# Five prompt segments of 128, 128, 256, 256, 256 tokens instead of four of 256, with separately scheduled row streams

**Profile.** One profiled execution on the slowest core, in us unless ns is written; L12 is line 12 of the kernel. 1 busy time (PEld: TensorE's weight loads), 2 busy tenths in 40 slices (PEclk: granted clock), 3 DMA queues, 4 the chain that ended last, 5 costly groups with the idle time before them and its releaser, 6 DMA issues. The chain is left out here.

```text
span 4199.6 us, 48966 instructions
## 1 busy us (share of the span) xinstructions
PE 2858.0 (68%) x18591; PEld 1580.0 (38%) x18591; DVE 2419.6 (58%) x5633; ACT 671.8 (16%) x1913; POOL 2387.5 (57%) x2194
## 2 busy tenths in 40 slices
PE   7887376787746777768567777667545666675566
PEld 5666354445413343446134343344112222330011
DVE  3427977565864555667855555569745465673311
ACT  3331122220011122101012222101011111000000
POOL 0001366665455665675765665665666776676764
PEclk9988677888977787879788987789767767687788
DMA  3125688889788988899998897998999999999997
GB/s 110 69 67 208 226 303 312 313 332 385 288 324 317 347 289 315 331 374 351 352 371 304 336 339 285 338 374 313 373 378 356 360 383 359 388 373 349 370 365 297
DMA packets 371523, 1325.36 MB, mean 316 GB/s; under 512 B 40188, under 2 KB 75416, under 8 KB 360152
## 3 DMA queue, kind: packets, MB, share of 16 engines
q0 software_dynamic: 314576, 1145.45, 72.7%
q1 hardware_dynamic: 56712, 176.79, 11.2%
HBM read 1310.53 MB, written 11.29 MB: 315 GB/s over the span
## 5 line engine op out<-in xcount | busy, mean ns | idle before, releaser
L752 POOL DMA_INDIRECT ring_u<-in_peer_u,idx x1088 | 1222.6, 1124 | 1088.3 <-DVE gates L1703 396.0
L1460 DVE CUSTOM_DVE_ANT_0 ring_u<-ring_u,h 128x1024 f32<-128x1024 f32 x1088 | 1294.2, 1224 | 568.3 <-DMA ring_u<-in_peer_u,idx 447.3
L752 POOL DMA_INDIRECT ring_v<-in_peer_v,idx_t x1042 | 1114.2, 1069 | 686.5 <-PE pacc L1110 347.9
L1110 PE MATMUL pacc<-ring_v,spread_w 128*32 128x512 f32 x4168 | 1029.2, 737 | 470.6 <-DMA ring_v<-in_peer_v,idx_t 343.0
L1110 PEld LDWEIGHTS pacc<-ring_v,spread_w 128*32 128x32 f32 x4168 | 170.5, 121 | 1050.5 <-DMA ring_v<-in_peer_v,idx_t 686.3
L1085 PE MATMUL pm<-arena 64*64 64x64 f32 (+1 forms) x6256 | 375.8, 257 | 273.8 <-issue 147.1
L1071 PE MATMUL pm<-hT,wts 128*128 128x256 f32 (+2 forms) x2656 | 544.9, 365 | 25.1 <-issue 14.0
L1071 PEld LDWEIGHTS pm<-hT,wts 128*128 128x128 f32 x2656 | 465.0, 208 | 144.6 <-issue 78.0
L1085 PEld LDWEIGHTS pm<-arena 64*64 64x64 f32 x6256 | 295.5, 157 | 434.7 <-issue 251.2
L1071 PE MATMUL pm<-wts,hT 128*128 128x384 f32 (+1 forms) x576 | 201.3, 504 | 7.5 <-DMA wts<-in_sets 7.4
L1071 PE MATMUL pm<-wts,mixT 128*128 128x128 f32 (+1 forms) x1152 | 148.2, 283 | 13.1 <-DVEq L541 5.1
(11 more groups left out here) (223 smaller groups left out, 2708.2 us busy)
## 6 DMA issues: line engine op xcount, KB each, us to landing
wts<-in_sets SPq DMA_DIRECT2D x82, 1536.0 KB
ring_u<-in_peer_u,idx POOLq DMA_INDIRECT x1088
ring_v<-in_peer_v,idx_t POOLq DMA_INDIRECT x1042
wts<-in_sets SPq DMA_DIRECT2D x11, 1024.0 KB
arena<-in_subkeys SPq DMA_DIRECT2D x5, 1024.0 KB
arena<-in_x_prompt SPq DMA_DIRECT2D x8, 512.0 KB
out<-arena SPq DMA_DIRECT2D x64, 64.0 KB
out<-h POOLq DMA_DIRECT2D x8, 512.0 KB
```

What stands on the lines that cost most here:

```text
L752: pool.indirect_dma_start(out=out, out_offset=None, in_=table, in_offset=bass.IndirectOffsetOnAxis(ap=index.bitcast(U32), axis=0)).then_in ...
L1110: x = pe.matmul(pacc[out, c, :], spread_w[:, blocks % 2, quad, place % EIGHTH, :], row[:, c * 512:(c + 1) * 512], start=(place == 0), stop ...
L1460: v.tensor_tensor_reduce(ring_u[:, row, :], ring_u[:, row, :], h1[:, g % 4, :], 1.0, 0.0, ALU.mult, ALU.add, dots[:, slot:slot + 1]).then_ ...
```

**Old kernel.**

| quantity | value |
|---|---|
| time, median of 3 runs | 4201.76 us (lowest 4198.4) |
| the profiled execution, its own time | 4201.42 us |
| its span in the profile | 4199.6 us |
| busy: PE / PEld / DVE / ACT / POOL | 68% / 38% / 58% / 16% / 57% |
| indirect transfers, first / second table | 1088 / 1088 |
| moved by DMA | 1325.36 MB, mean 316 GB/s |

**Task.**

```python
def _peer(h, wq, subkeys, u_tab, v_tab):
    ...
        idx = jnp.take_along_axis(cidx, sel, axis=-1)
        gate = jax.nn.softmax(top, axis=-1)
        u = jnp.take(u_tab, idx, axis=0).astype(f32)
        act = jax.nn.gelu(jnp.einsum('thed,td->the', u, xb.astype(f32)), approximate=False)
        vv = jnp.take(v_tab, idx, axis=0).astype(f32)
        return jnp.einsum('the,thed->td', gate * act, vv).astype(xb.dtype)
```

**Patch.** The first prompt segment of 256 tokens becomes two of 128, so that there are six segments and still nine tiles; the two-pass close of the first segment goes. Rounds that tie first-table rows of a tile to second-table rows of the tile before it are replaced by a table (`ROUNDS`): for each segment, a list of (share of the mixing, first-table rows, second-table rows). Opening and closing a tile's rows become separate steps for each table. The other engines' `open` and `close` code is split in the same way.

```diff
-        self.first_tile = n * NT
+        self.first_tile = first_tile
         self.pos = (SEQ if sample else start)
-        self.passes = [[t] for t in range(self.tiles)] if n == 0 else [list(range(self.tiles))]
+        self.passes = [list(range(self.tiles))]
-SEGMENTS = [Segment(i, False, i * SEG, SEG) for i in range(SEQ // SEG)] + [Segment(SEQ // SEG, True, 0, DEC)]
+SEGMENTS = [Segment(0, False, 0, P, 0), Segment(1, False, P, P, 1), Segment(2, False, SEG, SEG, 2), Segment(3, False, 2 * SEG, SEG, 4),
+            Segment(4, False, 3 * SEG, SEG, 6), Segment(5, True, 0, DEC, 8)]
...
-    if len(s.passes) == 1:
-        return [("project", s, 0), ("norm", s, 0), ("query", s, 0)] + [("topk", s, t) for t in range(s.tiles)], []
-    return ([("project", s, 0), ("norm", s, 0), ("query", s, 0), ("project", s, 1), ("topk", s, 0)],
-            [("norm", s, 1), ("query", s, 1), ("topk", s, 1)])
+    return [("project", s, 0), ("norm", s, 0), ("query", s, 0)] + [("topk", s, t) for t in range(s.tiles)]
...
-FIRST_ROUND = 0.42
...
+def u_rows(g, lo=0.0, hi=1.0):
+
+    n = u_pieces(g)
+    out = [("u", g, (q, part)) for q in range(round(lo * n), round(hi * n)) for part in range(2)]
+    return [("u_open", g, None)] * (lo == 0) + out + [("u_close", g, None)] * (hi == 1)
+
+
+def v_rows(g, lo=0.0, hi=1.0):
+
+    n = v_pieces(g)
+    out = [("v", g, (q, c)) for q in range(round(lo * n), round(hi * n)) for c in range(2)]
+    return [("v_open", g, None)] * (lo == 0) + out + [("v_close", g, None)] * (hi == 1)
...
+ROUNDS = {
+    1: [(0.48, u_rows(0), []), (0.52, [], v_rows(0, 0.0, 0.8))],
+    2: [(0.46, u_rows(1), v_rows(0, 0.8, 1.0)), (0.54, [], v_rows(1, 0.0, 0.8))],
+    3: [(0.38, u_rows(2), v_rows(1, 0.8, 1.0)), (0.36, u_rows(3), v_rows(2)), (0.26, [], v_rows(3, 0.0, 0.5))],
+    4: [(0.46, u_rows(4), v_rows(3, 0.5, 1.0)), (0.54, u_rows(5), v_rows(4))],
+    5: [(0.50, u_rows(6), v_rows(5)), (0.50, u_rows(7), v_rows(6))],
+}
...
-    for s in SEGMENTS[:-1]:
-        mixes = closed(s, 1) + merged(SEGMENTS[s.n + 1])
...
+    for s in SEGMENTS[1:]:
+        mixes = merged(s)
+        share, at, done, upto = [x[1] / sum(y[1] for y in mixes) + x[2] / sum(y[2] for y in mixes) for x in mixes], 0, 0.0, 0.0
+        for part, us, vs in ROUNDS[s.n]:
+            end, upto = at, upto + 2.0 * part
+            while end < len(mixes) and (upto > 1.99 or done < upto):
+                done += share[end]
+                end += 1
+            order += spread(mixes[at:end], us, vs)
+            at = end
     for g in range(SEGMENTS[-1].first_tile, len(TILES) + 1):
-        order += alternate(g)
+        order += alternate(u_rows(g) if g < len(TILES) else [], v_rows(g - 1))
     return order
```

More of the change, by code:

```diff
@@ L70, with __init__ @@
 class Segment:
-    def __init__(self, n, sample, start, width):
+    def __init__(self, n, sample, start, width, first_tile):
         self.n, self.sample, self.start, self.width = n, sample, start, width
@@ L91, in main_steps @@
         steps += [("rwkv", s, j), ("levels", s, j), ("chunks", s, j)]
-    return steps + [x for part in closing(s) for x in part]
+    return steps + closing(s)
 def closing(s):
-    if len(s.passes) == 1:
-        return [("project", s, 0), ("norm", s, 0), ("query", s, 0)] + [("topk", s, t) for t in range(s.tiles)], []
-    return ([("project", s, 0), ("norm", s, 0), ("query", s, 0), ("project", s, 1), ("topk", s, 0)],
-            [("norm", s, 1), ("query", s, 1), ("topk", s, 1)])
+    return [("project", s, 0), ("norm", s, 0), ("query", s, 0)] + [("topk", s, t) for t in range(s.tiles)]
 def pass_number(s, i):
@@ L132, in merged, with closed @@
             out += [y for y, at in zip(a, places) if at == i]
[L133 to L147, removed]
+    return out + closed(s)
+def closed(s):
+    both = stage("project", 1, [("main", "project", s, 0), ("main", "norm", s, 0)])
+    out = both[0] + both[1] + stage("query", 1, [("main", "query", s, 0)])[0]
+    for t in range(s.tiles):
+        out += stage("topk", s.tiles, [("main", "topk", s, t)])[0]
     return out
@@ L221, in cuts, with spread @@
     return [("ranks", 1, 1), ("first", 1, 2), ("second", 1, 2)]
[L224 to L229, removed]
+def u_rows(g, lo=0.0, hi=1.0):
[6 more added lines that the diff above has]
+    return [("v_open", g, None)] * (lo == 0) + out + [("v_close", g, None)] * (hi == 1)
+def spread(mixes, us, vs):
+    left_u, left_v, order = list(us), list(vs), []
+    n_u, n_v = len(us), len(vs)
     all_u, all_v = sum(x[1] for x in mixes), sum(x[2] for x in mixes)
     sum_u = sum_v = 0.0
+    while left_u and left_u[0][0] == "u_open" or left_v and left_v[0][0] == "v_open":
+        order.append((left_v if left_v and left_v[0][0] == "v_open" else left_u).pop(0))
     for name, free_u, free_v in mixes:
@@ L238, in spread @@
             if due_v:
-                order.append(("v", g - 1, left_v.pop(0)))
+                order.append(left_v.pop(0))
             if due_u:
-                order.append(("u", g, left_u.pop(0)))
+                order.append(left_u.pop(0))
             if not due_u and not due_v:
@@ L244, in spread, with alternate @@
     assert not left_u and not left_v
[L245 to L252, removed]
+    return order
+def alternate(us, vs):
+    opened, us = us[:1], us[1:]
+    started, vs = vs[:1], vs[1:]
+    out, n = started + opened, BESIDE if us else 0
     for i in range(n):
         out += vs[2 * i:2 * i + 2] + us[i * len(us) // n:(i + 1) * len(us) // n]
-    return [("open", g, None)] + out + vs[2 * n:] + [("close", g, None)]
+    return out + vs[2 * n:]
+ROUNDS = {
[5 more added lines that the diff above has]
+}
 def ring_homes():
@@ L276, in plan @@
     order = [("mix", None, x[0]) for x in merged(SEGMENTS[0])]
-    for s in SEGMENTS[:-1]:
-        mixes = closed(s, 1) + merged(SEGMENTS[s.n + 1])
[L279 to L284, removed]
+    for s in SEGMENTS[1:]:
[5 more added lines that the diff above has]
+                done += share[end]
                 end += 1
-            order += spread(g, mixes[at:end])
+            order += spread(mixes[at:end], us, vs)
             at = end
     for g in range(SEGMENTS[-1].first_tile, len(TILES) + 1):
-        order += alternate(g)
+        order += alternate(u_rows(g) if g < len(TILES) else [], v_rows(g - 1))
     return order
@@ L785, in _ @@
             for kind, g, arg in order:
-                if kind == "open" and g < len(TILES):
-                    seg, t = TILES[g]
+                if kind == "u_open":
                     pool.wait_ge(S["idx_ready"], g + 1)
@@ L832, in extra @@
             def extra(kind, g):
-                if kind == "open" and g > 0:
-                    rows = TILES[g - 1][0].rows
-                    act.wait_ge(S["weight_turned"], g)
+                rows = TILES[g][0].rows
+                if kind == "v_open":
+                    act.wait_ge(S["weight_turned"], g + 1)
                     tl.link(act.activation(wgt_t[:, 0:rows], pacc[:, 0, 0:rows], ACT.Copy))
[L837 to L846, removed]
+                    spread_block(g, 0)
+                    spread_block(g, 1)
+                elif kind == "u_close":
+                    act.wait_ge(S["u_used"], u_before(g + 1) * PIECE)
+                    act.activation(dots[:, 0:u_slots(g)], dots[:, 0:u_slots(g)], ACT.Gelu).then_inc(S["gelu_done"], 1)
+                elif kind == "v_close":
+                    tl.next(S["mv2s"])
+                    act.activation(sd2[0:rows, :], mv2[0:rows, 1:2], ACT.Sqrt, bias=eps_ln[0:rows, :]).then_inc(S["sd2s"], 1)
             def turned(s, t):
@@ L1115, in extra @@
             def extra(kind, g):
[L1116 to L1121, removed]
+                if kind == "v_open":
+                    rows = TILES[g][0].rows
+                    if g > 0:
+                        pe.wait_ge(S["f_read"], g)
+                    pe.wait_ge(S["weight_ready"], g + 1)
+                    if folds(g) == 1:
                         x = pe.transpose(pacc[:, 0, 0:rows], wgt[0:rows, :], ident[0:rows, 0:rows])
@@ L1124, in extra @@
                         for h in halves():
-                            x = pe.matmul(pacc[h, 0, 0:rows], wgt[h, 0:u_slots(g - 1)], ident[h, h], start=True, stop=True, skip_group_check=True)
+                            x = pe.matmul(pacc[h, 0, 0:rows], wgt[h, 0:u_slots(g)], ident[h, h], start=True, stop=True, skip_group_check=True)
                     x.then_inc(S["weight_turned"], 1)
@@ L1466, in extra @@
             def extra(kind, g):
[L1467 to L1471, removed]
-                    if g > 0:
[L1473 to L1486, removed]
+                if kind == "u_open" and folds(g) > 1:
+                    v.wait_ge(S["h1_twin"], 16)
+                    v.wait_ge(S["folded"], 1)
+                elif kind == "u_close":
+                    seg, t = TILES[g]
+                    n = u_slots(g)
+                    tl.next(S["gelu_done"])
+                    if g > 0:
```

(9 more changed lines are left out.)

**Effect.** The kernel now needs 1.8% more time.

The changed kernel takes 4281.4 us (median of 4 runs, 4271.11 to 4298.81) against 4201.76 us before on the same chip (median of three). The ratio is 1.0182 with a 95% interval of 1.0126 to 1.0237: slower by 1.8%, some 76 us. The profiled executions have spans of 4275.7 and 4199.6 us, 76 us apart as well.

A forecast was written before the change was run, and what follows sets the result against it. Row transfers were taken to set the pace once the first tile has its indices. Sum: 4202 - 115 (earlier start) + 38 (weights) + 30 (mixing) + 30 (single streams) = 4185 us, range 4075 to 4285.

The forecast's parts named there:

- the rival of 4290 us: Whole kernel: if single streams of rows are as slow as the first one, the time would be near 4290 us.
- from then on the row transfers set the pace: After the first tile's indices, row transfers limit the kernel: DMA share 0.97 beside the sample segment, 0.85 to 0.90 beside prompt segments.
- The term of 115 us for the earlier start: Ahead of the first norm: 320 us fall to about 205, first row leaves near 283, a gain of 115 us.
- The terms of 30 us for mixing and 38 us for weights: Beside the gathers: mixing that moves in adds about 30 us; 14 MB more weight traffic at 371 GB/s some 38 us.
- The term of 30 us for single streams: Beside segments 1, 2 and the end of 3, rows of only one table run: 30 us charged, as an estimate.
- The other rival, 4085 us: Prompt segments: freer stream order fills DMA gaps to 0.93, cancels the three charges and keeps the whole 115 us gain.
- 98 us of charges: The three costs set against the earlier start: 38 us for weights, 30 for mixing, 30 for rows of only one table.
- the sample segment and the rows behind it keep their time: From 2950 us to the end, the sample segment and the rows after it were to keep their work.

**Why the prediction was wrong.**

The prediction was 4185 us, 17 us less than before and no change at 2%; measured were 4281.4 us against 4201.76, a ratio of 1.0182 whose interval (1.0126 to 1.0237) leaves out 1. The time came out at the top end of the range given, 4075 to 4285 us, and close to the rival of 4290 us, in which stretches with rows of only one table are slow. Both are luck: the range was wide, and that rival's mechanism did not show, as told below.

**The main cause.** One more segment has to be mixed, and little hides it. With a quarter of the rows left in both kernels, so that mixing dominates (GpSimd waits 704 and 701 us for TensorE and VectorE to empty the two rings in the kernel before), the changed kernel takes 2885.2 us and the kernel before 2757.9: the two short segments cost 127 us more than the long one. That still holds the new order of the rows that are left, and their earlier start; but with all rows in the old pairs the short segments alone cost as much as the whole change, a ratio of 1.0198 against 1.0182. With all rows in the new order some 76 us are left. That the other 50 us come back from the earlier start, and from the rows being spread over more mixing, is argued and not shown by a run; they are small against the intervals.

**The step that failed** reads "from then on the row transfers set the pace", drawn from a DMA share of 0.97 at 371 GB/s. With it an earlier start was worth its whole time, and a longer mixing only 30 us. Cut to a sixteenth of their bytes, the transfers took the share beside the sample segment from 0.96 to 0.21 (370 to 62 GB/s), and the stage from 763 to 739 us; the whole kernel before still took 4154.8 us, in one run. What the rows cost is work of engines in a fixed order: 1.1 us on GpSimd with 0.3 us of issue, a 1.22 us product on VectorE or four matmuls on TensorE. With three quarters of the rows left out of the kernel before, a transfer came to 0.74 us beside prompt mixing, and to 1.4 to 1.6 us after it. The engines did wait for landings, and as long for short transfers as for whole rows (VectorE 480 and 447 us), so such a wait does not show that bytes are the limit. The Trainium skill's page "Perfetto Trace Analysis", section "Identifying the Most-Contended Engine", says that 16 DMA engines make their occupancy misleading and to judge by HBM utilization. The occupancy did mislead here, and so did the rate of 370 GB/s, which fell to a sixth at almost the same time. The Trainium skill's page "Perfetto Trace Analysis", section "What 'DMA-bound' means", lists, as a case of its own, an issuing engine that is solid with descriptor generation. The trace comes near it beside the sample segment, where issuing filled 660 of 763 us on GpSimd.

**The term of 115 us for the earlier start** was nearly right as a time and wrong as a price. The first indices came at 297 us (forecast: 283), 101 us earlier. Part of the 320 us could not halve: the first segment closed in two passes before, so that its output projection ahead of the first norm was of 128 tokens already, 128 matmuls and 18.5 us of TensorE in either kernel. And if rows do not set the pace, an earlier row is worth only the part of its work that mixing then hides. With the old segments and the first row 69 us later the kernel took 0.5% more, 22 us (3 to 41 by the interval).

**The terms of 30 us for mixing and 38 us for weights** were too small, 68 us together against 127 measured: the first had no working, and the second put the price on bytes. The 16.4 MB more (forecast: 14) do not matter as bytes, since 119 us separate the two kernels also with short transfers. What does not halve is the time on the engines. The first norm came at 219 us in place of 320, 68% of the time for half the tokens (forecast: 205). Up to it, in windows of the kernel before and of the changed one:

```profile
0.00:320.00 320.00, 265.76 (x2556) 204.16 (x2556) 107.25 (x243) 110.71 (x331) 2.37 (x9) 0.89 0.25 86
0.00:219.00 219.00, 159.45 (x1520) 131.69 (x1520) 68.11 (x206) 77.82 (x250) 2.37 (x9) 0.86 0.34 119
```

PE keeps 60% of its busy time, its weight loads 65%, VectorE 64% and ScalarE 70%; ScalarE's 18 table loads, 23 us, are the same for half the tokens. Some matmuls come close to half, as the 224 of one group of TensorE's projection in these windows, rows of 256 tokens before and of 128 after (busy us, mean ns | idle us):

```profile
L1071 PE MATMUL pm<-hT,wts 128*128 128x256 f32 x224 | 57.2, 419 | 3.1 <-ACT hT L875 2.1 <-ACT arena L861 0.6
L1071 PEld LDWEIGHTS pm<-hT,wts 128*128 128x128 f32 x224 | 47.7, 215 | 13.0 <-ACT hT L875 2.5 <-issue 2.5
```

```profile
L1082 PE MATMUL pm<-hT,wts 128*128 128x128 f32 x224 | 31.2, 304 | 3.0 <-ACT hT L886 2.1 <-ACT arena L872 0.5
L1082 PEld LDWEIGHTS pm<-hT,wts 128*128 128x128 f32 x224 | 30.2, 220 | 4.1 <-ACT hT L886 2.5 <-issue 1.6
```

The mean of one matmul falls only to 73%, but matmuls overlap: the busy time of the group falls to 55%, 0.139 us a matmul in place of 0.255. The Trainium skill's page "TensorE: Matmul & The Clock Gate", section "Back-to-back issue gap", says that in a stream of loads and matmuls both set the spacing. In these rows the columns set most of it, as the load ahead of each matmul stays at 215 to 220 ns.

Where the 127 us go shows in part in the kernels with a quarter of the rows, up to the indices of the first 256 tokens, before and changed:

```profile
0.00:481.00 481.00, 357.48 (x3292) 293.44 (x3292) 237.03 (x746) 131.42 (x389) 18.33 (x24) 0.85 0.34 120
0.00:635.00 635.00, 430.42 (x3742) 353.38 (x3742) 295.03 (x955) 179.50 (x564) 65.71 (x66) 0.79 0.42 151
```

Of the 154 us more, PE is busy in 73 and idle in 81. A segment ends in a top-k that leaves TensorE nearly without matmuls. The kernel before has one such end there, 441 to 481 us, and the changed kernel two, 268 to 304 and 612 to 635. In the last of them no matmul runs, and the granted clock is 0.50, the lower of its two levels (1.2 and 2.4 GHz); over the whole windows its mean is 0.85 and 0.79. How much of the 154 us is due to this lower clock, to VectorE and to waits between engines was not measured by itself.

**The term of 30 us for single streams**, stretches in which rows of only one table run, has no support, and neither has the rival of 4290 us. With the old pairs of rows put back on the short segments, the kernel took 1.0198 of the time before (1.0127 to 1.0269), no better than with the single streams. The stretch with one stream and a DMA share of 0.64 looked starved, yet 26 more transfers there made it 32 us longer. It was bound by the engines, TensorE busy for 274 of 351 us, with idle DMA engines.

The other rival, 4085 us, had a sum that does not come out as told: filling the prompt stages of the kernel before (797, 854 and 900 us at DMA shares of 0.85, 0.88 and 0.90) to 0.93 would be worth some 143 us, more than the 98 us of charges that it was to cancel. What held is that the sample segment and the rows behind it keep their time: 765 and 419 us, against 763 and 435 before.

**What to carry to other kernels.**

Before counting on a busy DMA engine as the limit, cut the bytes of the transfers and keep their number: if the time stays, price each transfer by the work of the engines that issue and consume it. Where mixing work and row work go through the same engines in one fixed order, they overlap only in part, here by about half, so that an earlier start is worth only a part of its time. Cutting a segment in half costs every fixed part twice; measure that with the other work thinned out, where it stands alone.

**What the runs showed of the hardware.**

- DMA engines read as 0.96 busy at 370 GB/s beside the sample segment and hardly limited it: with a sixteenth of the bytes they read 0.21 at 62 GB/s, and the stage took 739 in place of 763 us.
- An indirect transfer of 128 rows held GpSimd for 1.08 us plus 0.3 us of issue with rows of 4 KB, and for 1.12 to 1.20 us with pieces of 256 bytes, beside the sample segment: the cost goes by the transfer, not by its bytes.
- 224 fp32 matmuls of the projection, each behind a 128x128 weight load of 215 to 220 ns, kept TensorE busy for 57.2 us with 256 columns and for 31.2 us with 128, at granted clocks of 0.89 and 0.86 in these windows.
- ScalarE's table loads took 1.28 us each, and 18 of them (23 us) stood ahead of the first norm, with 256 tokens as with 128.
